# Relu squared on ScalarE, four slab buffers for fc2, and a later write-back of its bf16 copy

## The diff under test

ScalarE makes the relu from PSUM into `junk` (as float32) and then squares it from there into `hid`; GpSimd no longer takes part, and the buffer `rl` is gone. The slab buffers become four, and the `selb` constants, which lay in `rl`, lie in the fourth until the gate broadcast of FFN 0 has read them. In FFN 0 all slabs are cast loads and none is written. In FFN `1 + q % 4` slab `q` is cast and written; before that FFN it is cast, after it the copy is read. Cast loads become 16, 16, 12, 8 and 4 in FFN 0 to 4 (before: 16 and 6), stores 0, 4, 4, 4, 4 (before: 10 and 6). In FFN 0 one mixer stage (G1 of tile 3) moves from step 6 to step 7.

```diff
-LATE = range(6, 12)
+NB = 4
-        fc2buf = sb("fc2buf", [128, 3, 2, 1024], BF16)
+        fc2buf = sb("fc2buf", [128, NB, 2, 1024], BF16)
...
-                                (5, "F"), (5, "P4"), (6, "G0"), (6, "G1")):
+                                (5, "F"), (5, "P4"), (6, "G0"), (7, "G1")):
...
+        def wb(q):
+            return 1 + q % 4
         def cast(G):
-            return G < 16 or G - 16 in LATE
+            return G // 16 <= wb(G % 16)
         def written(G):
-            return G < 16 and G not in LATE or G - 16 in LATE
+            return G // 16 == wb(G % 16)
...
         def pool_slab(e, G):
-            sl = G % 3
-            if G >= 3:
-                e.wait_ge(S["p_fc2"], G - 2)
+            sl = G % NB
+            if G == 3:
+                e.wait_ge(S["p_bc"], 2)
+            elif G > 3:
+                e.wait_ge(S["p_fc2"], G - NB + 1)
                 w(e, "f2w%d" % sl, 16 * writes(sl, G))
...
         # GpSimd, step n
-                    e.wait_ge(S["a_relu"], n + 1)
-                    if n >= 3:
-                        e.wait_ge(S["p_fc2"], n - 2)
-                    elif n == 0:
-                        e.wait_ge(S["d_pf"], 12)
-                    e.tensor_tensor(out=hid[:, n % 3, :], in0=rl[:, jp % 2, :], in1=rl[:, jp % 2, :],
-                                    op=ALU.mult).then_inc(S["g_hid"], 1)
+                    if n == 1:
+                        pool_slab(e, 3)
                     if n >= 2:
-                        pool_slab(e, n + 1)
+                        pool_slab(e, n + 2)
...
         # TensorE, fc2 of step n
-            e.wait_ge(S["g_hid"], n + 1)
+            e.wait_ge(S["a_hid"], n + 1)
...
         # ScalarE, step n
-                    if n >= 2:
-                        e.wait_ge(S["g_hid"], n - 1)
-                    e.activation(out=rl[:, jp % 2, :], in_=ps[:, FB[jp % 2], :], func=AF.Relu).then_inc(S["a_relu"], 1)
+                    junk_free(e)
+                    e.activation(out=junk_f, in_=ps[:, FB[jp % 2], :], func=AF.Relu).then_inc(S["a_relu"], 1)
+                    if n >= 3:
+                        e.wait_ge(S["p_fc2"], n - 2)
+                    elif n == 0:
+                        e.wait_ge(S["d_pf"], 12)
+                    e.wait_ge(S["a_relu"], n + 1)
+                    e.activation(out=hid[:, n % 3, :], in_=junk_f, func=AF.Square).then_inc(S["a_hid"], 1)
+                    junk_at("a_hid", n + 1)
```

More of the change, by code:

```diff
@@ L58 @@
     "st_b0", "st_b1", "st_b2", "st_b3", "st_b4",
-    "f2p0", "f2p1", "f2p2", "f2w0", "f2w1", "f2w2", "f2r0", "f2r1", "f2r2",
+    "f2p0", "f2p1", "f2p2", "f2p3", "f2w0", "f2w1", "f2w2", "f2w3", "f2r0", "f2r1", "f2r2", "f2r3",
     "p_ada", "p_col", "p_bc", "p_bt", "p_fold", "p_tr", "p_z", "p_u", "p_v", "p_sp", "p_o", "p_fc1", "p_fc2", "p_f0",
     "a_th", "a_wsp", "a_fold", "a_gp", "a_sq1", "a_sq2", "a_h1", "a_h2", "a_t1", "a_t2", "a_z", "a_u", "a_vg", "a_vq",
-    "a_sqm", "a_relu", "a_sqf",
+    "a_sqm", "a_relu", "a_sqf", "a_hid",
     "d_psz", "d_sc", "d_wp", "d_fold", "d_row", "d_mc", "d_bt", "d_bb", "d_step", "d_r1", "d_r2", "d_h1", "d_h2", "d_t1", "d_t2",
     "d_zc", "d_s2", "d_pf", "d_rv", "d_vn", "d_ev", "d_gm", "d_rm", "d_res", "d_gf", "d_rf", "d_resf",
-    "g_init", "g_mask", "g_ad", "g_ya", "g_hid",
+    "g_init", "g_mask", "g_ad", "g_ya",
 )
@@ L125, in build @@
         tmp = sb("tmp", [128, 2, 512], F32)
-        rl = sb("rl", [128, 2, 512], F32)
         hid = sb("hid", [128, 3, 512], BF16)
@@ L161, in build @@
         ones = hid_f[:, 544:672]
-        selb = rl[:, 1, :].rearrange("p (j m) -> p j m", j=4)
+        selb = fc2buf[:, 3, :, :].rearrange("p j n -> p (j n)").bitcast(F32)[:, 0:512].rearrange("p (j m) -> p j m", j=4)
         mrow = gp2[:, 0:256]
+        junk_f = junk[:].bitcast(F32)
         rows_sb = fc2buf[:, 0, :, :].rearrange("p j n -> p (j n)").bitcast(F32).rearrange("p (r n) -> p r n", r=4)
@@ L204, in slab_rows @@
             return dram[q].rearrange("p (j n) -> p j n", j=2)
+        def wb(q):
+            return 1 + q % 4
         def cast(G):
-            return G < 16 or G - 16 in LATE
+            return G // 16 <= wb(G % 16)
         def written(G):
-            return G < 16 and G not in LATE or G - 16 in LATE
+            return G // 16 == wb(G % 16)
         def casts(G):
-            return len([g for g in range(G % 3, G + 1, 3) if cast(g)])
+            return len([g for g in range(G % NB, G + 1, NB) if cast(g)])
         def reads(G):
-            return len([g for g in range(G % 3, G + 1, 3) if not cast(g)])
+            return len([g for g in range(G % NB, G + 1, NB) if not cast(g)])
         def writes(sl, G):
-            return len([g for g in range(sl, G, 3) if written(g)])
+            return len([g for g in range(sl, G, NB) if written(g)])
         def copy_of(q):
-            return 16 + q if q in LATE else q
+            return 16 * wb(q) + q
         def w(e, name, v):
@@ L288, in sp_slab @@
                 c = copy_of(q)
-                e.wait_ge(S["p_fc2"], G - 2)
-                e.wait_ge(S["f2w%d" % (c % 3)], 16 * writes(c % 3, c + 1))
+                e.wait_ge(S["p_fc2"], G - NB + 1)
+                e.wait_ge(S["f2w%d" % (c % NB)], 16 * writes(c % NB, c + 1))
                 w(e, "f2w%d" % sl, 16 * writes(sl, G))
@@ L381, in gpsimd_program @@
             e.memset(Z[:, :, 0:16], 0.0).then_inc(S["g_init"], 1)
-            e.memset(rl[:], 0.0).then_inc(S["g_init"], 1)
+            e.memset(selb, 0.0).then_inc(S["g_init"], 1)
             e.memset(rows_sb, 0.0).then_inc(S["g_init"], 1)
@@ L552, in pe_fc2 @@
             n = 16 * i + jp
-            sl = n % 3
-            e.wait_ge(S["g_hid"], n + 1)
+            sl = n % NB
+            e.wait_ge(S["a_hid"], n + 1)
             if cast(n):
```

## The program it belongs to

```python
def block(x, c):                       # per sequence
    shift1, scale1, gate1, shift2, scale2, gate2 = split(silu(c) @ w_ada + b_ada, 6)
    h = rms_norm(x, norm1_pre) * (1 + scale1) + shift1
    z = h @ w_in                       # u, v (gMLP) and pooling groups
    y_a = u * (causal w_spatial @ layer_norm(v) + b_spatial)    # u, v = gelu(z_a)
    y_b = multiscale_pool(z_b) @ w_pool
    x = x + gate1 * rms_norm(concat(y_a, y_b) @ w_out, norm1_post)
    h = rms_norm(x, norm2_pre) * (1 + scale2) + shift2
    f = square(relu(h @ w_fc1)) @ w_fc2        # 1024 -> 4096 -> 1024
    return x + gate2 * rms_norm(f, norm2_post)
```

## Where the time went without the edit

| what | value |
|---|---|
| median of 3 runs | 1393.66 us (1392.78 to 1393.99) |
| the profiled execution's own time, its span | 1382.2 us, 1380.6 us |
| PE busy | 1283.4 us (93%) |
| ACT busy, POOL busy | 471.5 us (34%), 395.0 us (29%) |
| relu on ACT | 256 of 595 ns |
| square on POOL | 256 of 1084 ns |
| HBM read, written | 216.16 MB, 25.17 MB |

### One profiled run, no edit

The page is one execution under the profiler, slowest core; times in us unless marked ns, Lnnn a source line. Parts: engine busy times, 40 slices in busy tenths (PEclk is TensorE's granted clock), DMA queues, the critical chain, the costliest instruction groups (busy, mean ns, idle before and its releaser), DMA issues.

```text
span 1380.6 us, 26596 instructions; the slowest of 8 cores (1373.0 to 1380.6 us)
## 1 busy us (share of the span) xinstructions
PE 1283.4 (93%) x9026; PEld 840.5 (61%) x9026; DVE 558.6 (40%) x1382; ACT 471.5 (34%) x873; POOL 395.0 (29%) x421
## 2 busy tenths in 40 slices
PE   4778696979999999999999999999999999999996
PEld 1445363647666666767675666667676666666673
DVE  1257633433543635353534526353535435212122
ACT  1242432314333433424243434334243432332221
POOL 1014033413323233241423232231423232333231
PEclk9989898989999999999999999999999999999998
DMA  9989889477543435353443435353433434455453
GB/s 251 262 261 271 148 164 178 80 217 169 171 155 123 167 101 175 105 171 108 143 148 123 168 102 177 105 169 107 172 119 123 165 119 142 143 182 183 148 181 115
DMA packets 54572, 217.85 MB, mean 158 GB/s; under 512 B 6180, under 2 KB 6308, under 8 KB 49832
## 3 DMA queue, kind: packets, MB, share of 16 engines
q1 hardware_dynamic: 49400, 190.95, 41.8%
q0 software_dynamic: 5040, 25.20, 11.8%
HBM read 216.16 MB, written 25.17 MB: 175 GB/s over the span
## 4 chain that ended last, share of the span: by engine, by line
PE 83%; DMA 6%; DVE 4%; issue 4%; ACT 2%; POOL 2%; DVEq 0%; ACTq 0%; POOLq 0%; SPq 0%
PE ps L678 30%; PE ps L565 29%; PE ps L547 8%; PE ps L475 4%; PE ps L504 4%; PE ps L494 3%; DMA fc2buf<-w_fc 2%; DMA fc2s<-fc2buf 2%; PE ps L575 2%; PE ps L457 2%; DMA xb<-w_inT 1%; POOL hid L421 1%; DVE tmp L996 1%; PE ps L586 1%; ACT rl L839 0%
## 5 line engine op out<-in xcount | busy, mean ns | idle before, releaser
L565 PE MATMUL ps<-fc2buf,hid 128*128 128x512 bf16 x2048 | 484.8, 381 | 21.4 <-POOL hid L421 12.3
L678 PE MATMUL ps<-hP,fc_sb 128*128 128x256 bf16 x4096 | 487.3, 273 | 0.0
L421 POOL TENSOR_TENSOR hid<-rl 128x512 bf16<-128x512 f32 x256 | 276.6, 1084 | 638.5 <-ACT rl L839 608.9
L678 PEld LDWEIGHTS ps<-hP,fc_sb 128*128 128x128 bf16 x4096 | 399.8, 98 | 83.1 <-issue 0.7
L565 PEld LDWEIGHTS ps<-fc2buf,hid 128*128 128x128 bf16 x2048 | 198.5, 98 | 226.5 <-issue 37.0
L839 ACT ACTIVATE rl<-ps 128x512 f32<-128x512 f32 x256 | 152.4, 595 | 346.6 <-PE ps L678 342.9
L547 PE MATMUL ps<-w_out_sb,yT 128*128 128x512 bf16 x448 | 104.7, 388 | 9.6 <-POOL yT L374 6.8
L1145 DVE TENSOR_TENSOR tmp<-ps,gp 128x1024 f32<-128x1024 f32 x16 | 19.6, 1225 | 201.4 <-ACT junk L851 201.4
L363 POOL TENSOR_TENSOR tmp<-tmp 128x265 f32<-128x265 f32 (+1 forms) x78 | 51.0, 653 | 144.6 <-DVE tmp L910 139.0
L710 ACT ACTIVATE hP<-ps,mc 128x256 bf16<-128x256 bf16 x128 | 61.8, 563 | 73.4 <-PE ps L457 60.6
L547 PEld LDWEIGHTS ps<-w_out_sb,yT 128*128 128x128 bf16 x448 | 44.5, 100 | 62.5 <-issue 15.2
(11 more groups left out here) (104 smaller groups left out, 934.6 us busy)
## 6 DMA issues: line engine op xcount, KB each, us to landing
fc2buf<-fc2s SPq DMA_DIRECT2D x234, 512.0 KB, 3.4
fc_sb<-wada SPq DMA_DIRECT2D x24, 1024.0 KB, 20.3
xb<-x SPq DMA_DIRECT2D x32, 512.0 KB, 4.4
out<-xb SPq DMA_DIRECT2D x32, 512.0 KB, 2.9
fc2buf<-w_fc POOLq DMA_DIRECT2D x22, 512.0 KB, 8.6
fc_sb<-w_fc POOLq DMA_DIRECT2D x8, 1024.0 KB, 21.5
fc2s<-fc2buf SPq DMA_DIRECT2D x16, 512.0 KB, 6.7
w_out_sb<-w_out POOLq DMA_DIRECT2D x1, 2048.0 KB, 19.3
```

The source lines that it names most:

```text
L421: e.tensor_tensor(out=hid[:, n % 3, :], in0=rl[:, jp % 2, :], in1=rl[:, jp % 2, :], op=ALU.mult).then_inc(S["g_hid"], 1)
L565: ins = e.matmul(ps[:, 2 * s + hf, :], lhsT=hid[:, n % 3, jj * T + s * 128:jj * T + (s + 1) * 128], rhs=fc2buf[:, sl, jj, hf * 512:(hf + 1 ...
L678: ins = e.matmul(ps[:, FB[jp % 2], jj * T:(jj + 1) * T], lhsT=fc1_sb[:, jp // 4, k, (j % 8) * 128:(j % 8 + 1) * 128], rhs=h2T[:, k, :], st ...
```

## Measured

Faster: a run takes 1.0% less time than it did.

The kernel after takes 1377.3 us (median of 4, 1376.1 to 1383.1) against 1393.2 us before: a ratio of 0.9895 with a 95% interval of 0.9866 to 0.9924.

The account below looks back on a forecast made before the run. The prediction took the slab stream, with waits through write-backs, to bound FFN 0, and TensorE to bound the kernel from FFN 1 on. It summed 14 + 6 - 2 to 18 us less: 1376 us, range 1364 to 1390 us.

Parts of the forecast that it names:

- FFN 0 waits for the stores: FFN 0: stores hold up casts and GpSimd's squares; removing ten stores and giving slabs one more step wins 14 us.
- Squares, 6 us: fc2 waits 12.3 us in all for GpSimd's squares; ScalarE's square comes ahead of what held GpSimd up, winning 6 us.
- ScalarE has room: FFN 1: ScalarE is busy for 27.86 us, so 16 more operations fit there.
- More casts, 2 us: 34 more cast loads; FFN 1 gets ten casts for ten reads, a DMA share of about 0.87, costing 2 us.
- The way to slower, casts that saturate three FFNs: FFN 1 to 3: eight cores' casts saturate memory, fc2 waits for every slab; 34 us lost, 1408 us; slower 0.09.

## Looking back

### Why the number was right and some of its reasons wrong

The forecast was 1376 us, made of 14 us won in FFN 0 by taking the stores away and giving a slab one step more to land, 6 us won on the squares, and 2 us lost to more casts. Measured were 1377.3 us against 1393.2. The main cause of the gain is the square's move from GpSimd to ScalarE: put into the kernel before alone, it took 1372.3 to 1385.1 us against a median of 1394.6, a ratio of 0.9875 (0.9831 to 0.9920), as much as the whole change (0.9895). With the fourth buffer it took 1368.2 us; the new write-back then gave 9 us of that back (1377.2 us for the kernel after on the same chip). In what follows an FFN is the MLP of one tile, and full-clock cores are those whose granted clock never went to 0.81.

- **FFN 0 waits for the stores: wrong step.** The chain of waits of the kernel before named the stores, and the forecast said that GpSimd, waiting for them, held back the squares and a mixer stage. The wait was there, but little was won by taking the stores out of it. With the square on ScalarE and four buffers, and all ten stores still in FFN 0, GpSimd waited 20.5 us for stores on one core and 10.0 on another, and FFN 0 took 112.5 to 115.4 us; without stores 110.3 to 111.0. Of the fall from 129.3 us in the mean, the square made 7.5 us (121.8 with it alone), the fourth buffer 7.6 (114.2), and the stores 3.6 (110.6). With the new write-back alone, squares on GpSimd and three buffers, FFN 0 took 123.1 and 125.4 us, so that the stores gave some 5 there. Stores and the step more for a slab were one term of 14 us; together they gave 11, two thirds of it by the fourth buffer. That squares held back by GpSimd's wait cost time fits the 7.5 us, but what cured it was the move of the squares.
- **Squares, 6 us: right mechanism, too small a size.** They gave 7.5 us in FFN 0 and 16 us in FFN 1 to 11 (from 843.0 to 826.7 us together, on a full-clock core of each). The forecast took half of the 12.3 us for which the fc2 matmuls waited for GpSimd's squares, without a reason for the half; in FFN 1 to 11 TensorE had stood idle for 11.8 us in 26 waits (core 6), and all of it was won, and more. An FFN had 1.0 to 1.25 us without TensorE work in two or three waits and was 1.3 to 1.7 us longer than without them. By the profile eight fc2 matmuls take 1.89 us from their first start to their last end, and the next work starts 1.73 us after their first start where nothing is waited for: 0.16 us of the end lie under the next work, and each wait lays them bare beside its idle time. 26 times 0.16 and 11.8 make the 16 us.
- **ScalarE has room: right.** A square takes 632 ns there; FFN 1 came down to 75.2 us with ScalarE busy for 39.5.
- **More casts, 2 us: too small by far.** They cost 4 to 17 us in FFN 1 and 2 to 6 in FFN 2 on full-clock cores, against 75.2 us, and the new write-back as a whole cost about 9 us of the kernel's time, with what it won in FFN 0 already taken off. The forecast read a DMA share of 0.87 as room. In FFN 1 the share was 0.81 and 0.78 on two full-clock cores, lower than forecast, and the x tile still took 13.3 us to land on the second of them, where it was 4.1 before; ScalarE waited 12.8 us for it with a relu behind it. What was read as room says how busy the engines were, not how long a load that something waits for takes. Without any store in FFN 1, sixteen casts alone made it 81.8 and 84.7 us. Whether the core's own DMA engines or the memory that the cores share held the x tile up was not tried.
- **The way to slower, casts that saturate three FFNs: came in part.** FFN 1 grew by 6 to 22%, FFN 2 by 2 to 8%, FFN 3 by 1% at most. Without the fourth buffer and the square it is the whole result: the new write-back alone took 1444.1 us.
- **Not in the sum: the clock.** On full-clock cores the kernel after takes 1347 to 1363 us in the profiled execution, 14 to 30 us under the 1377 of before; the rows that the forecast was made from come from an execution in which no core went to 0.81. Most executions have cores with a mean clock near 0.96 instead of 0.98, before the change too, and those set the time; in the traces that is a stretch of about 155 us at 0.81 from FFN 0 on. In the kernel with the square and four buffers it made FFN 0 some 10 us longer (123.9 and 125.5 us against 112.5 to 115.4) and FFN 1 as much (84.5 and 85.1 against 75.2): its cores take 1342 to 1347 us or 1364 to 1367 us in one execution, 20 us apart. Before the change they were about 13 apart; why it was less is not shown, as no trace of that kernel has the stretch. The forecast also counted idle time alone in FFN 0. On core 0, which never went to 0.81, TensorE's idle time there fell from 27.4 to 14.8 us and its busy time from 100.0 to 96.1, at a granted clock of 0.91 before and 0.94 after.

On full-clock cores the terms as measured make 11 + 24 us won and 6 to 23 us lost, 12 to 29 us in all, as the spans show (14 to 30); on the cores that set the time 16 us were left. That the sum came to nearly the forecast 18 was chance: the squares' term was 18 us too small and the term of the stores and the fourth buffer 3 us too large, and the casts and the clock together took, by difference, 19 us where 2 were counted.

### What to carry to other kernels

When a chain runs through a wait of an in-order engine, ask which of its later work the others need, and move that work first: the wait may then cost little. Here GpSimd still waited up to 20.5 us for stores, and FFN 0 was within 4 us of having no stores. A DMA share below one isn't room for transfers that something waits for; compare their time to landing with the lead that the buffers give them, and look at the other loads on the same engines too. Try the parts of a combined change one by one, since one of them may pay for another: here the square and the fourth buffer paid for a write-back that cost 9 us.

### What was not expected of the hardware

TensorE's granted clock has a stretch at 0.81, 154 to 159 us in all on the cores of the kernel after that had it: 16 fc1 matmuls take 2.10 us in it and 1.75 us outside. It begins after a few steps of FFN 0, on core 5 between 180 and 190 us, and ends in FFN 1 between 340 and 350 us, while the engine works on without a gap from 330 to 360 us. The Trainium skill, "TensorE: Matmul & The Clock Gate", section "Seeing it yourself", states that a peak-current limiter takes a whole die to 13/16 of the clock and holds it while the load lasts. The level agrees (0.8125 in the trace); its reach and its length don't. In the profiled execution of the kernel after cores 2 and 3 of one die and 4 and 5 of the other were at 0.81 while the other two of each die were not, and it ended under full load; so here it goes by pairs of cores and for a time. In the profiled execution of the kernel before, all eight cores ran FFN 1 to 11 at full clock and none went to 0.81. Why some pairs are spared was not tried.

A cast load of a slab takes 7 to 9 us (medians) to land beside the other traffic, and a plain load of the same 512 KB 3.8 to 4.2 us in FFN 1 of the kernels with the old write-back.
